# Layer-norm sums of squares in four column groups of TensorE, in a two-block transformer kernel

### What is the reference?

```python
def layer_norm(x, g, b):
    xf = x.astype(jnp.float32)
    mu = xf.mean(-1, keepdims=True)
    var = jnp.square(xf - mu).mean(-1, keepdims=True)
    y = (xf - mu) * lax.rsqrt(var + EPS) * g.astype(jnp.float32) + b.astype(jnp.float32)
    return y.astype(x.dtype)

def second_block(x, ...):
    for l in range(DEPTH):          # DEPTH = 2
        x = layer_norm(ALPHA * x + mixer_sublayer(x, ...), ln1_g[l], ln1_b[l])
        x = layer_norm(ALPHA * x + conv_ffn(x, ...), ln2_g[l], ln2_b[l])
    return x
```

### Which lines change?

The product of a chunk's squares is turned round: a block of ones, 32 columns wide, is the stationary operand, and the 256 token columns of the squares move. Chunk c writes to partitions 32j to 32j + 31 with j = c mod 4, so that each of four groups of 32 array columns takes two chunks. ScalarE then copies the 128 x 256 result to a row buffer, and two products with that buffer as stationary operand and the constant sel (1.0 in rows 0, 32, 64 and 96) as the moving column add the four groups and bring the sums to token columns. Both columns now lie in one bank, and one square root takes both. Block 1 has the same form of product already (L682, `partials`).

```diff
+        ln_rows = core[:, 4352:4608]
-        LN_DVE, LN_ACT, LN_PE = 18, 9, 3
+        LN_DVE, LN_ACT, LN_PE = 18, 10, 4
...
                 for c in range(DC):
                     pe.wait_ge(ln_act, LN_ACT * m + c + 1)
-                    for tc in range(2):
-                        mm = pe.matmul(psum[(MISC, OUT_BANK)[tc]][:, 0:1], hlow[:, c, tc * P:(tc + 1) * P], ones[:, 0:1],
-                                       start=(c == 0), stop=(c == DC - 1))
+                    j = c % 4
+                    mm = pe.matmul(psum[MISC][32 * j:32 * j + 32, 0:SEQ], ones[:, 0:32], hlow[:, c, :], start=(c < 4), stop=(c >= 4))
+                mm.then_inc(ln_pe, 1)
+                pe.wait_ge(ln_act, LN_ACT * m + 9)
+                for tc in range(2):
+                    mm = pe.matmul(psum[OUT_BANK][:, tc:tc + 1], ln_rows[:, tc * P:(tc + 1) * P], sel[:, 0:1], start=True, stop=True)
                 mm.then_inc(ln_pe, 1)
...
                 act.wait_ge(ln_pe, LN_PE * m + 2)
-                act.activation(ln_std[:, 0:1], psum[MISC][:, 0:1], ACT.Sqrt, scale=1.0 / D, bias=eps)
-                act.activation(ln_std[:, 1:2], psum[OUT_BANK][:, 0:1], ACT.Sqrt, scale=1.0 / D, bias=eps).then_inc(ln_act, 1)
+                act.activation(ln_rows, psum[MISC][:, 0:SEQ], ACT.Copy).then_inc(ln_act, 1)
+                act.wait_ge(ln_pe, LN_PE * m + 3)
+                act.activation(ln_std, psum[OUT_BANK][:, 0:2], ACT.Sqrt, scale=1.0 / D, bias=eps).then_inc(ln_act, 1)
...
-                dve.wait_ge(ln_pe, LN_PE * m + 3)
+                dve.wait_ge(ln_pe, LN_PE * m + 4)
```

### Where does the old version spend its time?

One profiled execution on the slowest core, in us unless ns is written; L12 is line 12 of the kernel. 1 busy time (PEld: TensorE's weight loads), 2 busy tenths in 40 slices (PEclk: granted clock), 3 DMA queues, 4 the chain that ended last, 5 costly groups with the idle time before them and its releaser, 6 DMA issues.

```text
span 3241.9 us, 54462 instructions
## 1 busy us (share of the span) xinstructions
PE 3051.2 (94%) x22484; PEld 2659.8 (82%) x22484; DVE 1341.2 (41%) x2506; ACT 1149.5 (35%) x1769; POOL 1564.1 (48%) x1207
## 2 busy tenths in 40 slices
PE   5999999999998999998999979889999999999998
PEld 4787778889887787776778876889987998987998
DVE  3222246755554321233212356333455551445551
ACT  2212223323422322213222235333444664444563
POOL 1444444322123344443445530687853688654686
PEclk8999999999998999998999989999999999999999
DMA  7434332210002334434332320344441444441443
GB/s 288 168 124 169 121 108 91 86 45 3 2 3 78 130 123 169 151 115 155 119 135 87 115 80 14 117 176 154 178 156 66 142 169 169 147 153 66 143 171 127
DMA packets 58915, 389.91 MB, mean 120 GB/s; under 512 B 6480, under 2 KB 7760, under 8 KB 21360
## 3 DMA queue, kind: packets, MB, share of 16 engines
q1 hardware_dynamic: 49472, 322.07, 27.7%
q10 hardware_dynamic: 9072, 64.12, 5.5%
q0 software_dynamic: 192, 1.18, 0.1%
HBM read 386.29 MB, written 1.05 MB: 119 GB/s over the span
## 4 chain that ended last, share of the span: by engine, by line
PE 62%; POOL 18%; issue 13%; DVE 3%; ACT 2%; DMA 0%; POOLq 0%; ACTq 0%; DVEq 0%
POOL ring_lo L2619 18%; PE bank L647 16%; PE bank L648 15%; PE bank L649 15%; PE bank L682 2%; PE bank L1244 1%; PE bank L1149 1%; PE bank L1255 1%; PE bank L971 1%; PE bank L936 1%; PE bank L709 1%; PE bank L1137 1%; PE bank L828 1%; DVE core L2519 0%; PE bank L983 0%
## 5 line engine op out<-in xcount | busy, mean ns | idle before, releaser
L2619 POOL TENSOR_TENSOR ring_lo<-ring,w_hi 128x512 fp32r<-128x512 f32 (+1 forms) x832 | 1094.8, 1347 | 1246.5 <-ACT w_hi L1401 1246.1
L649 PE MATMUL bank<-h_hi,ring_lo 128*128 128x256 f32 (+1 forms) x3384 | 1117.6, 330 | 0.0
L647 PE MATMUL bank<-h_hi,w_hi 128*128 128x512 f32 (+1 forms) x2448 | 863.5, 353 | 51.7 <-POOL ring_lo L2619 28.6
L648 PE MATMUL bank<-h_lo,w_hi 128*128 128x512 f32 (+1 forms) x2448 | 849.1, 347 | 0.0
L649 PEld LDWEIGHTS bank<-h_hi,ring_lo 128*128 128x128 f32 x3384 | 652.5, 193 | 59.5 <-issue 0.5
L647 PEld LDWEIGHTS bank<-h_hi,w_hi 128*128 128x128 f32 x2448 | 469.4, 192 | 131.0 <-issue 50.1
L1401 ACT ACTIVATE w_hi<-ring 128x2048 fp32r<-128x2048 f32 (+2 forms) x226 | 395.2, 1749 | 413.3 <-PE bank L649 328.3
L648 PEld LDWEIGHTS bank<-h_lo,w_hi 128*128 128x128 f32 x2448 | 469.9, 192 | 52.8
L649 PE MATMUL bank<-hid_r,ring_lo 128*128 128x256 f32 (+1 forms) x1088 | 364.3, 335 | 0.0
L2025 DVE SCALAR_TENSOR_TENSOR core<-core,bank 128x512 f32<-128x512 f32 (+1 forms) x88 | 54.7, 621 | 651.8 <-ACT core L1469 651.8
L647 PE MATMUL bank<-hid_r,w_hi 128*128 128x512 f32 (+1 forms) x808 | 289.9, 359 | 2.3 <-POOL ring_lo L2619 2.3
(11 more groups left out here) (413 smaller groups left out, 4471.2 us busy)
## 6 DMA issues: line engine op xcount, KB each, us to landing
ring<-w SPq DMA_DIRECT2D x88, 1024.0 KB, 4.8
zbuf<-ada_later ACTq DMA_DIRECT2D x60, 1024.0 KB, 4.8
ring<-up SPq DMA_DIRECT2D x48, 1024.0 KB, 4.8
ring<-w SPq DMA_DIRECT2D x64, 704.0 KB, 4.0
ring<-mla_in SPq DMA_DIRECT2D x24, 1024.0 KB, 4.8
ring<-down SPq DMA_DIRECT2D x32, 768.0 KB, 4.3
ring<-dn_in SPq DMA_DIRECT2D x16, 1024.0 KB, 4.8
ring<-ada SPq DMA_DIRECT2D x12, 1024.0 KB, 12.3
```

Of the source, the lines that this page charges most:

```text
L647: pe.matmul(out, a[0], b[0], start=start, stop=False)
L648: pe.matmul(out, a[0], b[1], start=False, stop=False)
L649: return pe.matmul(out, a[1], b[0], start=False, stop=stop)
L2619: ins = pool.tensor_tensor(like(ring_lo[:, r, a:b], part), like(ring[:, r, a:b], part), part.bitcast(F32), ALU.subtract)
```

### How fast was the old version?

| What | Value |
|---|---|
| Time, median of 3 executions | 3239.9 us (3236.26 to 3246.45) |
| The profiled execution: its own time, its span | 3243.84 us, 3241.9 us |
| TensorE matmul busy; ScalarE; VectorE; GpSimd | 94%; 35%; 41%; 48% of the span |
| Granted TensorE clock, mean of the span | 0.968 |
| Granted clock, first norm, 2518 to 2526 us | 0.54 |
| Granted clock, second norm, 2744.5 to 2752 us | 0.50 |
| Granted clock, last norm, 3227.4 to 3229 us; 3229 to 3235 us | 0.87; 0.50 |
| The two products of L1337 in the last norm | 0.59 us together |
| VectorE's wait for the square roots (L2321), four norms together | 23.4 us; 5.5 in the first, 4.6 in the last |
| TensorE's waits for GpSimd's low parts from 2510 us on | 7.5 us in 6 waits |

### Faster or slower?

Run time stayed within half a per cent, down by 0.32%.

The changed kernel takes 3233.0 us against 3241.2 us for the kernel before, each the median of 14 executions. The ratio is 0.9968, with a 95% interval of 0.9954 to 0.9983, that is 5.5 to 15 us less. The ratio goes by all executions; the two medians alone differ by 8.1 us, or 0.25%. Single executions of either kernel spread over some 20 us, so the norms are read from the traces. The profiled execution after took 3228.13 us, with a span of 3226.2 us.

A forecast was written before the change was run, and what follows sets the result against it. The prediction took each norm as one chain of waits with TensorE otherwise unfilled; cutting four tails from 19.3 to 12.3 us saves 7.0 us at half clock, about 10.7 at full, so about 8, giving 3232 us, range 3227 to 3236.5.

The forecast's parts named there:

- The tail before is 19.3 us in four norms, and it is backlog: Behind the last square of each norm, old square-sum passes run on: 4.15 us in the last norm, about 5.0 to 5.2 elsewhere.
- The four groups overlap and keep up with the squares: In the turned square sums: block 1's units of 16 passes take 1.08 us each, so the groups match squares every 0.34 us.
- The new tail is 3.1 us at half clock and 2.1 at full: Behind the last square: two passes, a copy, four short passes, one root and handovers, 3.1 us at half clock, 2.1 at full.
- The last norm may keep full clock: Moving 256 columns a pass may hold the clock up in the last norm, so about 8 us saving is expected.
- the sum: Saving over the four norms: 19.3 - 12.3 = 7.0 us at half clock, about 10.7 at full; about 8 us expected.
- Nearly all of the gain reaches the end: After the norms: PE waits only 7.5 us in all for low parts, so nearly all of about 8 us reaches the end.
- Without overlap each norm grows by some 2 us, to 3248 us in all: Opposite case in the norms: eight chunks at half clock cost 6.8 us, giving 3248 us; slower had chance 0.03.
- The chances: For the whole kernel's time: 0.30 of faster by over 0.3%, 0.67 of within 0.3%, 0.03 of slower.

### Why the prediction held in its size, and where its steps missed

The main cause: before, the sums of squares were a backlog. TensorE made 32 passes one after the other in each norm, with the squares as weights, and these lasted 5.97 to 6.99 us, while the squares themselves were ready within 2.5 to 2.7 us. With the change the 16 passes are spread over four groups of array columns that work at the same time and keep up with the squares. The tail from the last square to the end of the root falls from 4.97, 5.34, 4.95 and 4.15 us to 2.90, 2.90, 2.49 and 2.05, together from 19.4 to 10.3 us. In the whole norms 10.15 us are saved. The median fell from 3241.2 to 3233.0 us (ratio 0.9968, 0.9954 to 0.9983). With all chunks sent to one group, everything else as in the change, the kernel took 3238.3 us, which can't be told apart from the time before (ratio 0.9996, 0.9978 to 1.0014), against 3232.5 us for the change run beside it (0.9973, 0.9951 to 0.9995). The norms took 35.0 us then, against 40.3 before and 30.1 with the change. So the overlap is worth 4.9 us in the norms of these traces; the other 5.3 came with 20 turned passes in place of 32 and a higher clock, and the runs do not separate these two.

Point by point:

- *The tail before is 19.3 us in four norms, and it is backlog.* This held: 19.4 us, most of it backlog. With six of the eight chunks left out of the old sums, the third norm's tail fell from 4.95 to 2.11 us and the kernel's time by 0.36% (0.15 to 0.57%).
- *The four groups overlap and keep up with the squares.* This held: 16 passes took 3.38 us in the first norm at half clock, and 5.33 us in one group at a clock that rose meanwhile; in the last norm, at full clock in both, they took 2.93 and 3.64 us. The forecast drew the overlap from 16 passes of block 1's products that were busy for 1.08 us, and set this against sixteen times the 379 ns that one pass lasts, or 6.1 us. That is not what passes in series cost, as one starts before the other has ended: 3.64 us here. The conclusion stands, since 1.08 is well below that too. The Trainium skill states in "TensorE: Matmul & The Clock Gate", Part 3, that matmuls with few stationary columns run at the same time when their outputs go to different 32-partition slices, and gives 2.38 times for three such tiles. The trace agrees that they overlap, by 2.93 us against 3.64, while here the squares set the pace (2.73 us).
- *The new tail is 3.1 us at half clock and 2.1 at full.* It measured 2.90 in the two norms whose tails ran at half clock and 2.05 in the last, all at full. The four turning passes were put too high: 1.01 us where 1.22 was the bound, and 0.60 where 0.75 was assumed.
- *The last norm may keep full clock.* It did: 1.00 through the norm, where it had been 0.62. The step left out what follows from it: the spreading product also runs at full clock then, 0.71 us in place of 1.22, in the third and the last norm. That is 1.0 us the sum did not have.
- *Nearly all of the gain reaches the end.* This step missed in the first pair of traces. The norms save 10.15 us there, of which 2.25 are given back between them, so 7.9 us are left from the first norm to the end. Of the 2.25, 1.37 lie between the second and the third norm: there the clock had fallen before the third norm's mean products, and the first pair of their passes took 1.22 us in place of 0.70. These and the two products behind them account for 0.94 of the 1.37 us (2.11 us to the first mean subtraction in place of 1.17). The sum looked for loss in waits for GpSimd's low parts, which stayed at 7.5 us; this part of the loss came through the clock, and the rest of the 1.37 is not located. The other 0.9 us lie behind the first and the third norm, where the half clock ended 0.9 and 1.3 us after VectorE's last chunk; before, it had ended 1.7 us ahead of it in both. When the changed kernel was profiled a second time, this fall was absent there, and that stretch was 248.3 us, as before; the norms saved 11.7 us, and 10.9 of them were left at the end.
- *Without overlap each norm grows by some 2 us, to 3248 us in all.* This alternative was priced wrongly. It put the eight chunks at 6.8 us, all at half clock; without overlap the 16 passes took 5.28 to 5.43 us in the first three norms and 3.64 in the last, and the clock was at full before each norm ended. Each norm was 0.9 to 1.9 us shorter than before.

So the forecast of 3232 us came close to 3233.0, with two steps off in opposite directions: about 2 us more saved in the norms than the 8 us of the sum, about 2 lost between them. That they cancelled was luck. The chances gave two thirds to a change within 0.3%; by the ratio it is 0.32%, just outside, and its interval (0.17 to 0.46%) lies across that line.

The clock has a share in the cause. The old products with 128 moved columns in place of one, still 32 passes in series, took 6.21 us in the last norm at full clock, the same as the change (6.24), and 33.2 us in all four. In the last norm the gain is therefore as well to be had from the clock alone. It is not the cause in the first norm, which with the change ran at half clock from end to end (0.50, where it was 0.56 before) and was still 2.06 us shorter. Nor is it in the tail of the second, which ran at half clock in both traces and fell from 5.34 to 2.90 us. In the third norm part of the gain is the clock: it was back at full before the spreading product, which took 0.71 us in place of 1.23. The wide old form took 3239.5 us (ratio 0.9993, 0.9973 to 1.0013), and in its trace only 4.1 of the 7.1 us saved in the norms reached the end. Of the rest, 1.45 us were lost behind the first norm, where the half clock outlasted VectorE's work on the chunks by 3.4 us.

### What carries over to other kernels?

When many short products follow operands that come one by one, compare the time of all products with the time in which the operands come; only what sticks out behind the last operand can be gained, and here the change took 9.1 of 19.4 us away. Price the new tail at both clock levels, and count the products behind it as well, since they run at one level or the other too. Judge a change of a third of a per cent by the stretches it touches: the unchanged part ahead of the norms began them anywhere from 2506.5 to 2519.4 us.

### What did the runs show of the hardware?

- One-column passes did not keep the clock. In the last norm before, the clock was 0.87 over the first 1.6 us of these passes and 0.50 after that, though matmuls were in the array without a break; with 128 columns moved in the same 32 passes it stayed at 1.00, and they took 3.84 us in place of 5.97, 0.12 us each. In the other three norms the clock fell to half under the wide passes as well, but was back before the norm ended (spreading product 0.71 us), which it never was with one column (1.22 and 1.23 us).
- With the 16 passes of 256 columns one after the other, all four norms ended at full clock (spreading product 0.71 us), the third too, which had begun at half clock (its first mean products took 1.22 us). With the same passes overlapped, the first norm began and ended at half clock in both profiles of the change (0.50, spreading product 1.22 and 1.23 us). But the third norm of the first profile, overlapped and begun at half clock, ended at full (1.22 us for its first mean products, 0.71 for the spreading product), so overlap alone does not settle the level.
- Half clock cost little where TensorE had to wait for another engine anyway. Behind the first norm it lasted 5.2 us in the kernel before and ended 1.7 us ahead of VectorE's last chunk; from the first norm's end to the second norm it took 214.8 us. With the change it lasted 7.8 us and ended some 0.9 us after the last chunk, and the same stretch took 215.1 us. In the old form with 128 moved columns it ended 3.4 us after the last chunk, and the stretch took 216.2 us.
